# Layer 0 page attention: the biases of four quarters by one product of 128 rows, and a sequence's new tokens opening its sum of values

**Profiler page.** How to read it: one execution, slowest core, us unless ns; L and a number is a source line. 1 busy time by engine, 2 the same in 40 slices (tenths; PEclk the granted TensorE clock), 3 DMA queues, 4 the chain that set the end, 5 groups by cost and what they waited for, 6 DMA issues and landing times. The chain is left out here.

```text
span 2365.4 us, 47746 instructions
## 1 busy us (share of the span) xinstructions
PE 2058.9 (87%) x18117; PEld 1864.3 (79%) x18117; DVE 1359.7 (57%) x2556; ACT 787.1 (33%) x1407; POOL 268.6 (11%) x430
## 2 busy tenths in 40 slices
PE   5987798779999996997789978988987786999998
PEld 3963675559999996994589968988974486999998
DVE  5335432458887634327366658876753358888732
ACT  3110332125544102012266654554531215454300
POOL 0001444000000000000012222212223100000000
PEclk8996889889999997997899988999998998999999
DMA  9328889452333221216320014434358613333221
GB/s 374 94 99 325 289 315 379 167 205 73 107 102 91 93 74 48 79 56 250 131 70 1 2 36 123 122 97 137 108 175 319 221 63 89 94 104 106 94 80 63
DMA packets 238678, 322.56 MB, mean 136 GB/s; under 512 B 18424, under 2 KB 195013, under 8 KB 231148
## 3 DMA queue, kind: packets, MB, share of 16 engines
q1 hardware_dynamic: 215317, 239.18, 31.0%
q0 software_dynamic: 21248, 77.62, 9.4%
q10 hardware_dynamic: 1887, 2.73, 0.3%
HBM read 311.56 MB, written 16.42 MB: 139 GB/s over the span
## 5 line engine op out<-in xcount | busy, mean ns | idle before, releaser
L2618 PE MATMUL ps<-CHi,W1H 128*128 128x256 f32 x768 | 221.8, 289 | 37.3 <-DVE CLo L2721 37.3
L2619 PE MATMUL ps<-CLo,W1H 128*128 128x256 f32 x768 | 219.8, 286 | 0.0
L2620 PE MATMUL ps<-CHi,W1L 128*128 128x256 f32 x768 | 219.6, 286 | 0.0
L943 PE MATMUL ps<-XHup,WLup 128*128 128x272 f32 x640 | 185.1, 289 | 0.0
L943 PE MATMUL ps<-XHup,WHup 128*128 128x272 f32 x640 | 183.8, 287 | 1.3 <-DVE G L1092 1.3
L943 PE MATMUL ps<-XLup,WHup 128*128 128x272 f32 x640 | 184.5, 288 | 0.0
L2618 PEld LDWEIGHTS ps<-CHi,W1H 128*128 128x128 f32 x768 | 150.0, 195 | 39.5 <-DVE CLo L2721 28.9
L2140 DVE TENSOR_REDUCE NM<-ps 128x1 f32<-128x128 f32 (+1 forms) x224 | 89.6, 403 | 125.3 <-PE ps L2019 89.2
L484 PE MATMUL ps<-XHdn,WHdn 128*128 128x272 f32 x704 | 147.9, 292 | 12.8 <-remote 5.5
L2099 ACT ACTIVATE P<-ps,NM 128x128 f32<-128x128 f32 (+1 forms) x224 | 101.5, 459 | 161.4 <-DVE NM L2140 156.6
L2619 PEld LDWEIGHTS ps<-CLo,W1H 128*128 128x128 f32 x768 | 150.1, 195 | 0.0
(11 more groups left out here) (560 smaller groups left out, 5323.5 us busy)
## 6 DMA issues: line engine op xcount, KB each, us to landing
H<-in_w_up SPq DMA_DIRECT2D x72, 512.0 KB, 5.0
Wearly<-in_w_mod SPq DMA_DIRECT2D x24, 1024.0 KB, 13.6
RAWdn<-in_w_down SPq DMA_DIRECT2D x14, 1408.0 KB, 6.6
RINGf<-in_cache_fox_k SPq DMA_DIRECT2D x48, 256.0 KB, 5.9
RINGf<-in_cache_fox_v POOLq DMA_DIRECT2D x44, 256.0 KB, 6.2
RINGf<-in_cache_fox_v SPq DMA_DIRECT2D x44, 256.0 KB, 8.3
RAWin<-in_nsa_w_in SPq DMA_DIRECT2D x20, 512.0 KB, 3.6
RINGf<-in_cache_fox_k POOLq DMA_DIRECT2D x38, 256.0 KB, 5.9
```

What stands on the lines that cost most here:

```text
L943: last = self.nc.tensor.matmul(self.ps[:, bank + b, 0:HALF], wt[:, w, k, :], x[:, k, :], start=start and k == 0 and n == 0, stop=k == 3 an ...
L2618: nc.tensor.matmul(out, WH[:, sig, k, w], hi, start=(k == 0 and m == 0), stop=False, skip_group_check=True)
L2619: nc.tensor.matmul(out, WH[:, sig, k, w], lo, start=False, stop=False, skip_group_check=True)
L2620: last = nc.tensor.matmul(out, WL[:, sig, k, w], hi, start=False, stop=(k == KU - 1), skip_group_check=True)
```

**Starting point.**

| what | value |
|---|---|
| time, median of 3 runs | 2363.45 us (2356.68 to 2365.94) |
| the profiled execution: its own time, its span | 2367.18 us, 2365.4 us |
| TensorE busy, weight loads | 2058.9 us (87%), 1864.3 us (79%) |
| VectorE busy | 1359.7 us (57%) |
| ScalarE busy | 787.1 us (33%) |
| mean granted TensorE clock | 0.923 |
| stage of the change | about 239 to 442 us of the span |
| products with SEL (line 1714) | 256 records, 246.3 to 413.9 us |
| products of the new tokens' values (line 1746) | 16 records, 281.4 to 438.2 us |

**Reference program.**

```python
def fox_attention(q, k, v, logf, pos0):
    cum = jnp.cumsum(logf.astype(jnp.float32), axis=1).transpose(0, 2, 1)
    cum_q = cum[:, :, pos0:pos0 + T]
    ...
        logits = jnp.einsum('bqhd,bkhd->bhqk', qi, k, preferred_element_type=jnp.float32) * scale
        logits = logits + ci[..., :, None] - cum[:, :, None, :]
        mask = (k_pos[None, :] <= q_pos[:, None])[None, None]
        p = masked_softmax(logits, mask)
        return jnp.einsum('bhqk,bkhd->bqhd', p.astype(v.dtype), v)
# k and v: the pages of the sequence by page_table, and behind them its 4 new tokens
```

**Modification.** SEL is laid out anew, with the four quarters side by side in 128 columns for each n, and is loaded by four DMAs, one for each quarter, whose pieces are 128 bytes long, in place of one with pieces of 2 KB. The four bias products of a group become one product with 128 columns of weights. The product of the new tokens' values moves from behind a sequence's last group of values to ahead of its first one, before the wait for those pages; its semaphore goes, and those who waited for it wait for the count of used groups.

```diff
-        self.SEL, self.MASK, self.SAME = sb("SEL", [P, self.PAGES, R]), ...
+        self.SEL, self.MASK, self.SAME = sb("SEL", [P, self.PER, P]), ...
...
+    def valued_by(self, b):
+        return self.index["v", b, self.PER - 1] + 1
...
-        sp.dma_start(self.SEL[:, :, :].rearrange("p n r -> p (n r)"), self.k.i["const"][:, CONST:at]).then_inc(self.const_in, 16)
+        for a in range(self.QUARTERS):
+            sp.dma_start(self.SEL[:, :, a * self.R:(a + 1) * self.R], self.k.i["const"][:, CONST:at].rearrange("p (a n r) -> p a n r", a=self.QUARTERS, r=self.R)
+                         [:, a, :, :]).then_inc(self.const_in, 16)
...
-                for a in range(QUARTERS if hp == 0 else 0):
-                    nc.tensor.matmul(ps[a * R:(a + 1) * R, S, n * P:(n + 1) * P], self.SEL[:, PER * a + n, :], self.EP[:, b, :],
+                if hp == 0:
+                    nc.tensor.matmul(ps[:, S, n * P:(n + 1) * P], self.SEL[:, n, :], self.EP[:, b, :],
                                      start=False, stop=False, skip_group_check=True)
...
                 if b:
                     pe.wait_ge(self.heads_out, b)
+                pe.wait_ge(self.new_out, b + 1)
+                nc.tensor.matmul(ps[0:R, OUT, :], self.PTN[:, :], self.VN, start=True, stop=False, skip_group_check=True)
             landed(k)
             for a in range(QUARTERS):
                 last = nc.tensor.matmul(ps[a * R:(a + 1) * R, OUT, :], self.PTT[:, n * P + a * R:n * P + (a + 1) * R], rows[:, a, :],
-                                        start=(n == 0), stop=(n == PER - 1 and a > 0), skip_group_check=True)
+                                        start=(n == 0 and a > 0), stop=(n == PER - 1), skip_group_check=True)
...
-            if n == PER - 1:
-                pe.wait_ge(self.new_out, b + 1)
-                nc.tensor.matmul(ps[0:R, OUT, :], self.PTN[:, :], self.VN, start=False, stop=True, skip_group_check=True).then_inc(self.pv, 1)
...
-        pe.wait_ge(self.const_in, 32)
+        pe.wait_ge(self.const_in, 80)
...
         # copy_turned(b) on ScalarE
             if b:
-                act.wait_ge(self.pv, b)
+                act.wait_ge(self.used, self.valued_by(b - 1))
...
         # output(b) on VectorE
-            dve.wait_ge(self.pv, b + 1)
+            dve.wait_ge(self.used, self.valued_by(b))
...
         # ahead of the sequences on VectorE
-        dve.wait_ge(self.const_in, 32)
+        dve.wait_ge(self.const_in, 80)
```

More of the change, by code:

```diff
@@ L1638, in tiles @@
         self.O = sb("Of", [P, 512])
-        self.SEL, self.MASK, self.SAME = sb("SEL", [P, self.PAGES, R]), sb("MASK", [R, NB, NS]), sb("SAME", [P, P])
+        self.SEL, self.MASK, self.SAME = sb("SEL", [P, self.PER, P]), sb("MASK", [R, NB, NS]), sb("SAME", [P, P])
         self.const_in = sem("fd_const")
         self.queries, self.scores, self.maxima, self.probs = (sem("fd_" + n) for n in ("queries", "scores", "maxima", "probs"))
-        self.turned, self.turned_out, self.new_turned, self.new_out, self.pv, self.o_out, self.o_turned, self.heads_out = (sem("fd_" + n) for n in (
-            "turned", "turned_out", "new_turned", "new_out", "pv", "o_out", "o_turned", "heads_out"))
+        self.turned, self.turned_out, self.new_turned, self.new_out, self.o_out, self.o_turned, self.heads_out = (sem("fd_" + n) for n in (
+            "turned", "turned_out", "new_turned", "new_out", "o_out", "o_turned", "heads_out"))
         self.m_turned, self.row_ready, self.row_exp, self.spread, self.weighed, self.summed, self.share_read, self.dc = (sem("fd_" + n) for n in (
             "m_turned", "row_ready", "row_exp", "spread", "weighed", "summed", "share_read", "dc"))
+    def valued_by(self, b):
+        return self.index["v", b, self.PER - 1] + 1
     def phases(self, step):
```

**Estimate beforehand.** TensorE and the page loads were both taken as close to full. Later SEL 3 us, less 1 for the moved product and 0.6 for the merged bias products, gave about +1.5 us: 2365 us, between 2356 and 2375.

**Outcome.** The kernel needs nearly the same time, 0.44% more.

| | before | changed |
|---|---|---|
| median, 20 runs each | 2361.26 us | 2370.86 us |
| lowest and highest | 2353.75 to 2365.94 us | 2363.31 to 2380.94 us |
| ratio, 95% interval | | 1.0044 (1.0032 to 1.0055) |
| profiled execution: time, span | 2367.18 us, 2365.4 us | 2373.1 us, 2371.2 us |

The kernel became slower by 0.44%, some 10 us: clear of the noise, within the 0.5% that the forecast calls no change (the interval's upper end, 0.55%, lies just outside), and inside its range.

A forecast was written before the change was run, and what follows sets the result against it.

The forecast's parts named there:

- a late load of SEL: Start of the pages' stage: the four loads served one after another, 20 us; SEL lands at 259, everything behind moves 13 us, to 2376 us.
- the one put at next to nothing: Bias products in 32 groups: one wide product at 0.38 us in place of 0.40, 0.6 us gained in all.
- the merge: Four bias products of a group made one wide product: 0.38 us against 0.40, 0.6 us gained over 32 groups.
- a full weight load that no longer hides: At the wide bias product on TensorE: could take back the 0.6 us gained over 32 groups.
- The load of SEL: Start of the pages' stage: 2048 small pieces land at about 249 us, so the whole stage starts some 3 us later.
- The new tokens' product: Moved to each sequence's front, it lies in the wait for pages, expected only near the end: about 1 us gained.
- The bound: Where the change acts, TensorE (28.43 of 30 us) and page loads (DMA 0.89) are both close to full.

**Why the forecast held within its range, and where its sum was wrong.**

The kernel went from 2361.26 to 2370.86 us, ratio 1.0044 (1.0032 to 1.0055). The forecast was 2365 us, 1.5 us over the time then known, in a range of 2356 to 2375. The range held the time, but by luck: the only way to a time so far up that the forecast priced was a late load of SEL (2376 us), which did not occur. The sum behind it named the wrong cause: of its three terms, the one put at next to nothing made the loss.

**The main cause: the wide bias product among narrow products.** The forecast said that a group's four bias products (SEL with EP) of 32 columns run side by side in the array and so take no longer than one product of 128 columns, 0.40 against 0.38 us, and concluded that the merge is worth 0.6 us in all. The first half was right and is the reason why nothing could be gained. The second half priced the product by rows where wide products follow wide ones. In this kernel it stands between narrow products with keys on both sides. There the changed kernel goes from one bias product to the next in 1.42 us where the kernel before took 1.10: the wide product starts 0.12 us later behind the same eight narrow ones, and the narrow ones go on 0.41 us behind its start in place of 0.22. 32 times 0.32 us is 10.2 us, and the stage of the pages, the part of the kernel that holds all 32 groups of keys, grew by 9.8 us, from 203.8 to 213.6, in one execution of each. With the wide product and its layout of SEL alone, the new tokens' product left in its old place, the kernel was as slow (ratio 1.0055, 1.0034 to 1.0075); with all of the change but the wide product it was faster than before (0.9983, 0.9970 to 0.9995), and the step was 1.09 us again. The forecast did mention that a full weight load that no longer hides could take back its 0.6 us, and in the trace the wait does stand at the weight loads of the wide product; it was mis-sized, as it costs 0.3 us and more in each of the 32 groups.

It is the change of width that costs, not the wide product. With the four wide products of a sequence in a row ahead of its narrow ones, the kernel was level with the one before (0.9991, 0.9978 to 1.0005) at the same 32 wide products; in the trace of the same kernel with part of the biases left out, four in a row behind another wide product took 0.99 us in all at full clock, 0.25 us each. With a wide product ahead of each group, where 14 of the 32 still followed narrow products with keys, the ratio was 1.0012 (0.9997 to 1.0026), between the two. There a wide product that followed a wide one started 0.06 us behind it, and one that followed narrow ones came 0.13 us late.

The Trainium skill, on its page "TensorEngine Tiling (Array Packing)" under Key Properties, states that changing the tiling mode, and not just the tile, drains TensorE. The trace agrees in that each change between the two widths costs time: 0.32 us for the two around one product. What inside the engine makes up these 0.32 us, emptying the array or the load of 128 columns of weights that can't start ahead, the runs do not tell apart; the weight loads of the wide product waited 8.2 us in 32 places for nothing that the profile names.

**The load of SEL, the constant that the bias products read: forecast 3 us, measured none.** The forecast scaled the landing time of a load with 1024 pieces of 192 bytes (5.1 us) by the number of pieces. The four loads with 2048 pieces of 128 bytes landed 3.2 to 3.7 us after their issue, where the one load of 2 KB pieces had taken 3.3; from the first issue to the last landing it was some 5.2 us, not 10. The path was wrong, too: the forecast let the first product with keys start when SEL is there, but in the kernel before SEL landed at 242.1 us and that product ran at 246.1, behind a product of the prompt that waited for VectorE until 245.07. By these times SEL could have come some 3 us later (an estimate, 242.1 to 245.07) without holding that product up. It ran 7.27 us after the stage's first copy in both kernels. The strongest way to a slower kernel that was named, these loads one after another for 20 us, did not occur.

**The new tokens' product: forecast 1 us gained, measured 1.2 to 7.1.** With narrow bias products and the rest of the change, the move and the four loads, the kernel gained 4 us (1.2 to 7.1). With wide ones the move made no difference clear of noise (ratio 1.0044 with it, 1.0055 without). One place is seen in the changed kernel's trace, in the timeline of TensorE near the end:

```profile
423.77 1.04 PE L1740 MATMUL ps<-TOK,PTN 32*32 32x512 f32 x2
425.36 1.06 PE L1743 MATMUL ps<-RINGf,PT 128*32 128x512 f32 x8 [0.55 <-DMA RINGf<-in_cache_fox_v]
```

The product lies where TensorE then waits another 0.55 us for pages; in the kernel before it stood behind the last values of that sequence and ahead of the turn of the next, 0.97 us on that path (425.69 to 426.66). In the other seven sequences no wait for pages stands right behind it. This is the mechanism that was forecast, at about its size. Whether the gain is really larger than that is not shown: the interval reaches down to 1.2.

**The bound.** That TensorE is close to full where the change acts was right enough: over the whole stage it was busy for 168.4 of 203.8 us before and 185.1 of 213.6 after, and what each group lost came through: 10.2 us by 32 steps at full clock, 9.8 us in the stage, 9.6 us in the medians. Against the kernel with narrow bias products and the rest of the change, TensorE was busy for 10.5 us more and the stage 11.4 us longer, at nearly the same granted clock (0.86 and 0.85). An estimate by the clock of each group comes to as much: in the changed kernel's trace the step behind the wide product is 0.41 or 0.42 us in 22 groups and 0.73 us, at half clock, in ten, and 22 times 0.32 and 10 times 0.45 us is 11.5 us.

**What to carry to other kernels.**

Four narrow products that ran side by side in strips were as quick here as one wide product among its like (0.22 against 0.25 us), so merging them saved instructions and no time; count the start-to-start steps and not the records. Before putting a product of another width into a run of equal ones, price the two changes of width (here 0.32 us at full clock), and put it beside products of its own width, where four in a row cost 0.25 us each. A part of a change that is worth having (here all but the wide product, ratio 0.9983) can be hidden by another, so time the parts apart. Before charging a later load to the path, look at what its reader waits for already.

**What the runs showed that had not been expected.**

Four loads, together 2048 pieces of 128 bytes, each landed about as soon after its issue (3.2 to 3.7 us) as one of 128 pieces of 2 KB (3.3 us), while the DMA engines were busy for 0.82 of the time (236.2 to 241.5 us). And the price of a change of width is not hidden by the products that run around it: at the start of the stage, where the granted clock was 0.50 (1.2 GHz) in both kernels after TensorE had waited for 11.8 us, the changed kernel steps more slowly as well, from bias to bias in 2.59 us (244.07 to 246.66) where the kernel before took 2.14 (246.54 to 248.68):

```profile
244.07 0.80 PE L1719 MATMUL ps<-EP,SEL 128*128 128x128 f32 x2
...
246.66 0.80 PE L1719 MATMUL ps<-EP,SEL 128*128 128x128 f32 x2
```

```profile
246.54 0.65 PE L1714 MATMUL ps<-EP,SEL 128*32 128x128 f32 x8
...
248.68 0.65 PE L1714 MATMUL ps<-EP,SEL 128*32 128x128 f32 x8
```
